# Hybrid decoder block: two conditioning halves moved back, an early load of the merge's first second-half input, and two banks for the norm sums

**Profiler page.** How to read it: one execution, slowest core, us unless ns; L and a number is a source line. 1 busy time by engine, 2 the same in 40 slices (tenths; PEclk the granted TensorE clock), 3 DMA queues, 4 the chain that set the end, 5 groups by cost and what they waited for, 6 DMA issues and landing times.

```text
span 2358.4 us, 38202 instructions; the slowest of 8 cores (2345.8 to 2358.4 us)
## 1 busy us (share of the span) xinstructions
PE 2208.6 (94%) x13391; PEld 1133.9 (48%) x13616; DVE 1035.4 (44%) x1862; ACT 852.4 (36%) x1318; POOL 230.8 (10%) x253
## 2 busy tenths in 40 slices
PE   4789989999999999989999999799999999999998
PEld 3334434444444444456666665444444444444444
DVE  2424114526565656564554554322223724133526
ACT  4520110015455555555556666511112620111014
POOL 1000000002111111121111111100001200000000
PEclk6799989999999999999999999899999999999999
DMA  9744445361104040212222220768874220513103
GB/s 218 107 72 72 66 78 90 46 98 18 18 19 73 19 72 19 41 34 50 34 34 33 33 33 20 119 191 210 213 211 94 43 39 5 87 17 54 19 1 143
DMA packets 147831, 167.71 MB, mean 71 GB/s; under 512 B 46560, under 2 KB 126432, under 8 KB 143552
## 3 DMA queue, kind: packets, MB, share of 16 engines
q0 software_dynamic: 111088, 85.01, 25.3%
q1 hardware_dynamic: 36560, 80.25, 10.9%
HBM read 226.12 MB, written 19.92 MB: 104 GB/s over the span
## 4 chain that ended last, share of the span: by engine, by line
PE 85%; DVE 5%; DMA 4%; issue 3%; ACT 2%; another core or an unknown queue 0%; POOL 0%; DVEq 0%; SPq 0%; ACTq 0%; POOLq 0%
PE psum L486 12%; PE psum L457 12%; PE psum L463 12%; PE psum L864 9%; PE psum L1292 5%; PE psum L1523 5%; PE psum L861 4%; PE psum L1510 4%; PE psum L1245 4%; PE psum L1273 3%; PE psum L1544 2%; PE psum L1249 2%; PE psum L1612 2%; DMA wC<-w_cond 2%; DMA xs<-x 2%
## 5 line engine op out<-in xcount | busy, mean ns | idle before, releaser
L514 ACT ACTIVATE sa<-psum 128x512 bf16<-128x512 f32 x176 | 104.6, 596 | 682.6 <-PE psum L457 682.6
L457 PE MATMUL psum<-hT,wA 128*128 128x512 bf16 x1366 | 334.7, 384 | 16.1 <-DMA wA<-w_ffn_in 6.3
L529 DVE TENSOR_TENSOR actb<-psum,sa 128x512 bf16<-128x512 f32 x176 | 121.6, 692 | 509.3 <-PE psum L463 479.1
L463 PE MATMUL psum<-hT,wA 128*128 128x512 bf16 x1387 | 333.4, 382 | 1.1
L486 PE MATMUL psum<-actb,wB 128*128 128x512 bf16 x1377 | 309.0, 379 | 3.7 <-DVE actb L529 2.0
L543 DVE SCALAR_TENSOR_TENSOR xT<-psum,gatef,xT 128x512 f32<-128x512 f32 x256 | 191.7, 750 | 100.2 <-PE psum L486 86.5
L457 PEld LDWEIGHTS psum<-hT,wA 128*128 128x128 bf16 x1408 | 137.8, 98 | 184.2 <-issue 24.9
L463 PEld LDWEIGHTS psum<-hT,wA 128*128 128x128 bf16 x1408 | 138.3, 98 | 168.6 <-issue 4.2
L486 PEld LDWEIGHTS psum<-actb,wB 128*128 128x128 bf16 x1408 | 137.1, 98 | 167.9 <-issue 10.9
L1292 PE MATMUL psum<-d_V,d_P 128*128 128x129 bf16 x2176 | 177.0, 222 | 4.1 <-DVE d_oall L1387 2.7
L1338 ACT ACTIVATE d_P<-psum,d_ab 128x1024 bf16<-128x1024 f32 (+3 forms) x160 | 149.7, 985 | 62.7 <-PE psum L1273 38.6
(11 more groups left out here) (155 smaller groups left out, 2576.7 us busy)
## 6 DMA issues: line engine op xcount, KB each, us to landing
m_gin<-ret_sp SPq DMA_DIRECT2D x32, 1024.0 KB, 5.8
wA<-w_ffn_in POOLq DMA_DIRECT2D x20, 1024.0 KB, 13.0
wC<-w_cond POOLq DMA_DIRECT2D x14, 1024.0 KB, 8.4
m_din<-diff_sp SPq DMA_DIRECT2D x16, 768.0 KB, 5.2
wB<-w_ffn_out POOLq DMA_DIRECT2D x10, 1024.0 KB, 10.4
xs<-x SPq DMA_DIRECT2D x16, 512.0 KB, 10.6
ret_sp<-r_gst SPq DMA_DIRECT2D x16, 512.0 KB, 2.6
out<-ost SPq DMA_DIRECT2D x16, 512.0 KB, 2.7
```

The lines of the kernel that those rows point to most:

```text
L457: a = pe.matmul(pa[:, :], lhsT=wa[:, kc, ft * 128:(ft + 1) * 128], rhs=t.hT[:, kc, tsl(tb)], start=kc == 0, stop=kc == KC - 1)
L463: b = pe.matmul(pb[:, :], lhsT=wb[:, kc, ft * 128:(ft + 1) * 128], rhs=t.hT[:, kc, tsl(tb)], start=kc == 0, stop=kc == KC - 1)
L529: dve.tensor_tensor(out=t.actb[c % 2][:, ft, tsl(tb)], in0=t.ps[2 + n % 2][:, :], in1=t.sa[n % 2][:, :], op=ALU.mult).then_inc(s.f_act[i], 1)
```

**Starting point.**

| | before |
|---|---|
| time, median of 3 runs | 2360.73 us |
| profiled execution, time | 2360.33 us |
| its span, slowest core | 2358.4 us |
| spans of the 8 cores | 2345.8 to 2358.4 us |
| granted clock, mean of a core | 0.972 to 0.981 |
| TensorE busy | 2208.6 us (94%) |
| VectorE busy | 1035.4 us (44%) |
| ScalarE busy | 852.4 us (36%) |
| DMA | 167.71 MB, mean 71 GB/s |

**Computes.**

```python
def modulate(x, g, shift, scale):
    return rmsnorm(x, g) * (1 + scale[:, None, :]) + shift[:, None, :]

mod = (silu(c) @ w_cond + b_cond).reshape(B, 3, 3, D)           # conditioning, D = 1024
h = modulate(x, g_norm[0], mod[:, 0, 0], mod[:, 0, 1])          # norm 0
x = x + 0.5 * mod[:, 0, 2] * swiglu(h, w_ffn1_in, w_ffn1_out)   # S = 2048, D_FF = 2816
h = modulate(x, g_norm[1], mod[:, 1, 0], mod[:, 1, 1])          # norm 1
rq, rk, rv, rg, dq, dk, dv, gates = split(h @ w_in)
y_ret = (silu(rg) * norm(retention(rq, rk, rv))) @ w_ret_out    # 4 heads; 2048 rows of w_ret_out
y_diff = (rmsnorm(diff_attention(dq, dk, dv)) * 0.8) @ w_diff_out   # 8 heads
y = sigmoid(gates[0]) * y_ret + sigmoid(gates[1]) * y_diff      # the merge
x = x + mod[:, 1, 2] * (y @ w_out)
h = modulate(x, g_norm[2], mod[:, 2, 0], mod[:, 2, 1])          # norm 2
x = x + 0.5 * mod[:, 2, 2] * swiglu(h, w_ffn2_in, w_ffn2_out)
return rmsnorm(x, g_final)
```

**Modification.** Halves 0 and 1 of the conditioning weights are multiplied behind segments (1, 2) and (1, 3) in place of (1, 0) and (1, 2); half 2 and all later ones keep their places. The merge's first second-half input has a buffer of its own, `m_gin1a`, in the place of the q tiles of attention head 6; it is loaded at head 7 instead of after head 7, and the weights of the merge's second quarter, which go to the same place, are loaded after the first merge step has read it. The sums of norms 1 and 2 alternate between banks 7 and 0, so that the sum of a block waits for the root of the block before last.

```diff
@@ -312,6 +312,11 @@
     return t.rstd0[tb] if i == 0 else t.rstd[tb % 2]
 
 
+def norm_bank(t, tb):
+
+    return t.ps[7 * (tb % 2)][:, :]
+
+
 def act_norm_sq(act, t, s, i, tb, j):
     n = 8 * tb + j
     x_ready(act, s, i, tb, j)
@@ -331,14 +336,14 @@
 def pe_norm_pair(pe, t, s, i, m):
 
     tb, j = divmod(m, 4)
-    if j == 0 and tb:
-        pe.wait_ge(s.n_sd[i], tb)
-    elif m == 0 and i == 1:
-        pe.wait_ge(s.mod, 5)
+    if j == 0 and tb >= 2:
+        pe.wait_ge(s.n_sd[i], tb - 1)
     elif m == 0:
-        pe.wait_ge(s.m_u, 32)
+        pe.wait_ge(*((s.f_silu[0], NPAIR) if i == 1 else (s.m_s, 64)))
+    elif m == 4:
+        pe.wait_ge(*((s.mod, 5) if i == 1 else (s.m_u, 32)))
     pe.wait_ge(s.n_add[i], m + 1)
-    pe.matmul(t.ps[7][:, :], lhsT=t.ones32[:, :], rhs=t.sq[i][2 * m % 4][:, :], start=j == 0,
+    pe.matmul(norm_bank(t, tb), lhsT=t.ones32[:, :], rhs=t.sq[i][2 * m % 4][:, :], start=j == 0,
               stop=j == 3).then_inc(s.n_mm[i], 1)
 
 
@@ -346,7 +351,7 @@
     act.wait_ge(s.n_mm[i], 4 * (tb + 1))
     if tb >= 2:
         act.wait_ge(s.nT[i], 8 * (tb - 1))
-    act.activation(out=rstd_of(t, i, tb)[:, :], in_=t.ps[7][:, :], func=AF.Sqrt, scale=1.0 / D,
+    act.activation(out=rstd_of(t, i, tb)[:, :], in_=norm_bank(t, tb), func=AF.Sqrt, scale=1.0 / D,
                    bias=t.eps[:, 0:1]).then_inc(s.n_sd[i], 1)
 
 
@@ -492,7 +497,9 @@
 
     for c, tb in SEG[i][1:]:
         pe_ffn_in(pe, t, s, i, c, tb)
-        if i == 0 and c and tb % 2 == 0:
+        if i == 0 and c == 1 and tb >= 2:
+            pe_mod_half(pe, t, s, tb - 2)
+        elif i == 0 and c >= 2 and tb % 2 == 0:
             pe_mod_half(pe, t, s, 3 * (c - 1) + tb // 2)
         if i == 0 and (c, tb) == (2, 3):
             pe_mod_half(pe, t, s, 5)
@@ -878,6 +885,7 @@
 
 def pe_ret(pe, t, s):
     pe.wait_ge(s.const_b, 32)
+    pe.wait_ge(s.n_sd[1], 3)
     pe_ret_proj(pe, t, s, 0, (0, 1))
     pe_norm_pair(pe, t, s, 1, 14)
     pe_norm_pair(pe, t, s, 1, 15)
@@ -1207,6 +1215,9 @@
     sp.wait_ge(s.rsp[1], 16 * 8)
     sp.dma_start(out=t.m_gin[0][:, :, :], in_=d.ret_sp[0, :, 0:8, :]).then_inc(s.m_gi[0], 16)
     for h in range(8):
+        if h == 7:
+            sp.wait_ge(s.d_pv, 7 * NU)
+            sp.dma_start(out=t.m_gin1a[:, :, :], in_=d.ret_sp[0, :, 8:16, :]).then_inc(s.m_gi[1], 16)
         for qb in range(NB):
             e = 4 * h + qb
             sp.wait_ge(s.d_nrm, e + 1)
@@ -1459,7 +1470,7 @@
     ka, c0 = A_MRG + qd, qd * 256
     wA_free(pool, s, ka)
     if qd == 1:
-        pool.wait_ge(s.d_pv, 7 * NU)
+        pool.wait_ge(s.m_pr, 2)
     off = 0
     for src, k in ((d.win[:, O_G0 + c0:O_G0 + c0 + 256], 8), (d.wro[:, c0:c0 + 256], 16), (d.wdo[:, c0:c0 + 256], 8)):
         v = t.wA[ka % 2][:, off:off + k * 256].rearrange("p (k c) -> p k c", k=k)
@@ -1478,7 +1489,6 @@
 
 def sp_merge(sp, d, t, s):
     sp.wait_ge(s.d_pv, 8 * NU)
-    sp.dma_start(out=t.m_gin[1][:, :, :], in_=d.ret_sp[0, :, 8:16, :]).then_inc(s.m_gi[1], 16)
     sp.wait_ge(s.dsp[0], 16 * 3)
     sp.wait_ge(s.dsp[1], 16 * 3)
     sp.wait_ge(s.d_nrm, 8 * NB)
@@ -1519,8 +1529,9 @@
         pe.wait_ge(s.m_gi[half], 16 * (k + 1))
     if k and half == 0:
         pe.wait_ge(s.m_t, 2 * (k - 1) + yc + 1)
+    src = t.m_gin1a if k == 0 and half == 1 else t.m_gin[half]
     for kc in range(8):
-        i = pe.matmul(t.ps[4 * yc + 2][:, :], lhsT=w[:, 8 * half + kc, ys], rhs=t.m_gin[half][:, kc, :],
+        i = pe.matmul(t.ps[4 * yc + 2][:, :], lhsT=w[:, 8 * half + kc, ys], rhs=src[:, kc, :],
                       start=half == 0 and kc == 0, stop=half == 1 and kc == 7)
     if half == 1:
         i.then_inc(s.m_pr, 1)
@@ -1629,6 +1640,7 @@
 
 
 def pe_ffn2_first(pe, t, s):
+    pe.wait_ge(s.n_sd[2], 3)
     pe_ffn_in(pe, t, s, 2, 0, 0)
     pe_norm_pair(pe, t, s, 2, 14)
     pe_norm_pair(pe, t, s, 2, 15)
@@ -1907,6 +1919,7 @@
     t.d_dst = [f(f"d_dst{k}", [128, S], BF16) for k in range(2)]
     t.m_gin = [f("m_gin0", [128, 8, 512], BF16)]
     M = f.at
+    t.m_gin1a = nc.alloc_sbuf_tensor_at("m_gin1a", [128, 8, 512], BF16, offset=t.wA1)
     spare = Arena(nc, t.wA1, t.wA1 + 16384)
     t.d_Q, t.d_K = [], []
     for k, place in enumerate((f, spare)):
```

**Outcome.** The changed kernel takes 2334.42 us (median of four runs, 2332.7 to 2335.7), the kernel before, timed beside it, 2360.73 us (median of three, 2360.3 to 2364.0). The profiled execution has a span of 2331.6 us on its slowest core, core 0 (before: core 6, 2358.4 us).

The account below looks back on a forecast made before the run. The prediction took TensorE to bound the kernel where the change acts, unbroken except for three kinds of wait. Gains of 10 + 8 + 6 = 24 us off 2360.7 gave 2337 us, range 2331 to 2348.

Parts of the forecast that it names:

- 10 + 8 + 6: Predicted gains in us for the conditioning, the merge and the norms, summed to 24 us off 2360.7.
- Conditioning: Multiplying the first two conditioning halves later removes half 1's wait, half 6's 10.6 us wait stays; gain 10 us.
- the 9 us: TensorE's wait for the load of conditioning half 1, 19.6 - 10.6 = 9.0 us, expected to go.
- The 1 us allowed for a weaker restart: Conditioning: perhaps 1 us more gained because TensorE restarts weaker after the wait for half 1.
- Merge: With the first second-half input there beforehand, TensorE goes on at about 1519.7 us; gain 6 to 9.8 us, say 8.
- the 8 us: Gain predicted at the merge's start, from the 9.8 us wait for its first second-half input.
- 2 to 3 us were set aside for a wait for the diff input: Merge: the diff input, wanted two groups later, can't be issued before about 1517.7 us and may cost 2 or 3 us.
- now load in the first one: Merge: weights of the second quarter load during the first quarter after the change, with some 60 us for it.
- The forecast's way to a slower kernel: Later weight load crowds the merge's inputs; TensorE waits some 10 us in each of the first four steps, ending near 2377 us.
- Norms: Norm sums: 7.3 us of TensorE's waits for the square root go, VectorE may give a little back; gain 6 us.

**Why the prediction was right in the sum, and where its terms were off.**

The main cause of the 27 us is two waits of TensorE on transfers that the change takes off the path that sets the end: moving the two conditioning halves alone took 12.5 us off, and the merge's early input with the later weights alone 11.1 us. The two banks for the norm sums alone gave 2.8 us. The sum, 26.4 us, agrees with what the whole change measured (2334.4 us, 27.4 us off, ratio 0.9884), each known to some 3 to 5 us. The forecast of 24 us (10 + 8 + 6, 2337 us) came close in part by luck, because two terms were too small and one too large.

- **Conditioning: right in the mechanism, small by 2.5 us.** The forecast was that half 1, wanted one segment later, would have landed by then, and that half 6 keeps its wait. Both held: no wait for the first two halves, and one of 8.4 to 11.7 us for half 6 on the eight cores. The mis-sized term is the 9 us, read on core 6 alone. Cores 0, 3 and 5, whose spans were within 2.1 us of core 6's, had waited 11.6, 11.0 and 10.5 us for the same half. The 1 us allowed for a weaker restart was near: behind the wait, on core 6, the 32 small products took 0.99 us for 0.78 and the next seven large ones 2.85 for 1.67, 1.4 us more. These lines are of the kernel before:

```profile
164.97 0.99 PE psum L244 x32
...
166.21 2.85 PE psum L457 x7
```

- **Merge: the gain was 11 us for 8, and half of it had another cause than the one given.** Two terms of the 8 us were off. No slower restart was allowed for here, but behind the wait of 9.8 us, on core 6 of the kernel before, the 16 products with the late input (the trace has 15 of them) took 5.6 us, from 1529.48 to 1535.10, where the next 16, at the full clock, took 3.45 us: 2.2 us more. And 2 to 3 us were set aside for a wait for the diff input; it was 1.5, 1.1 and 0.4 us on three cores and none on five. On the cause, the forecast put all of the gain down to the early load and said that the second quarter's weights "now load in the first one", as if they had been loaded earlier. They had not: in the kernel before GpSimd sent them at 1514.96 us, 2.8 us ahead of the input, because its last epilogue piece stood in front of them, whatever their semaphore said. Making only these loads wait until the first merge step had read its input took 4.7 us off and cut the step from 25.6 to 19.1 us, with the input loaded as late as ever; loading the input late in the changed kernel lost 7.1 us of its gain (step 19.4 us for 13.8). So about half is the weights' crowding and half the late issue. The forecast's way to a slower kernel, that the later weights crowd the merge's inputs, did not come: the later steps of the merge took 262.5 us in both kernels, and it was in the kernel before that the weights crowded an input that TensorE waited for.

```profile
1529.48 1.01 PE psum L1523 x2
...
1530.72 4.55 PE psum L1523 x13
```

- **Norms: 2.8 us for 6.** The forecast took the 7.3 us of waits for the root as the price of the one bank, and let VectorE give back a little. The waits did go, but the next one stood close behind: those for GpSimd's pair sums grew from 1.1 to 4.9 us, with two banks alone as in the whole change. In VectorE's order the residual of tile 5 stands behind the reciprocal (3.35 us) and two products, and the square and the pair sum follow it. With the residual and the square put ahead in the changed kernel, the waits fell to 1.3 us and the time to 2329.6 us, 3.5 to 4.8 us less.

The two terms that were too small fell short by 2.5 and 3.1 us, and the one too large made up 3.2 us of that. What a wait is worth is not its length: the two waits on transfers gave more, with the slower restart behind them, and the waits for the root gave less, with the next releaser close behind.

**What to carry to other kernels.**

When a load lands late, look at which queues were busy between its issue and its landing, and at when the other engine's loads really went out: a semaphore in the code tells when they may go, not when the engine gets to them. Price a wait on all cores that end near the slowest, not on the slowest alone, and add the slower products behind it. And before a wait is booked as a gain, follow the next releaser behind it: here the second bank's 7.3 us were worth 2.8 until VectorE's order changed as well.

**What the runs showed of the hardware that was not expected.**

A load of 1 MB (`m_gin`, the merge's first second-half input) landed in 5.43 us with only loads of its own queue behind it, and in 11.64 us with GpSimd's weight loads in flight (core 6; over the eight cores 5.2 to 7.3 us and 9.5 to 12.2). The changed kernel's early load of it, at head 7, also falls beside weight loads of GpSimd (1.12 MB of them in the same 11.2 us on core 0) and took 10.7 to 13.2 us, but there nothing waits for it. While the input was on its way beside the weights, the packets of the weights' queue took time worth 75.7% of the engines for 1.06 MB in 2095 packets (about 510 bytes each), those of the input's queue 52.3% for 1.54 MB in 747 (about 2 KB each): the queue with the small packets took more time for fewer bytes. The two together moved 224 GB/s, the input's queue alone 296. This is compatible with the Trainium skill, "DMA: Bandwidth & Descriptors", section "Queues, rings and completion order", which says that each engine takes turns between the queues at the granularity of a packet; the trace shows only the times, not the turns, nor whether a packet of the profile is a packet of that page. What in the weight loads slows the other is open: they differ from it in packet size, in queue, and in that they convert float32 weights to bf16, and no run parts the three.

TensorE came back from long waits at a lower granted clock. In the kernel before (core 6) it was 0.55 in 165 to 169 us, behind a wait of 9.0 us, and 0.60 in 1529.4 to 1535 us, behind one of 9.8 us: most of both stretches at the 1.2 GHz level. In the stretches after them (169 to 181 us and 1535 to 1545 us), with TensorE busy again, it was 1.00, the 2.4 GHz level. Behind the first of these waits the products took 1.4 us more than at the higher level, behind the second 2.2 us.

```profile
165.00:169.00 4.00, 3.76 (x40) 2.03 (x42) 0.00 (x0) 0.00 (x0) 0.88 (x1) 0.55 0.18 11
169.00:181.00 12.00, 11.95 (x57) 5.40 (x56) 2.07 (x3) 2.39 (x4) 0.00 (x0) 1.00 0.51 85
1529.40:1535.00 5.60, 5.30 (x15) 2.09 (x17) 0.69 (x1) 0.00 (x0) 0.00 (x0) 0.60 1.06 288
1535.00:1545.00 10.00, 9.95 (x47) 4.50 (x46) 3.46 (x5) 1.79 (x3) 0.00 (x0) 1.00 1.21 285
```

Each row gives a stretch and its length, busy us of PE, PEld, DVE, ACT and POOL (with instructions), the granted clock, the DMA share and GB/s. With the early input the stretch 1495 to 1510.4 us, the same step of the merge, ran at 1.00 throughout on core 0, its wait of 1.5 us included.
